# One modulation tile ahead of the last two w_2 slabs, gate columns on GpSimd, eight TensorE products taken out

### Which function is being tuned?

```python
c_act = silu(c)                                       # c: (1, 1024)
mod = (c_act @ w_mod + b_mod).reshape(1, 6, 1024)     # w_mod: (1024, 6144)
shift1, scale1, gate1, shift2, scale2, gate2 = mod    # along the axis of six
...
h = modulate(rmsnorm(x, g_ffn), shift2, scale2)
a, b = split(h @ w_13)                                # w_13: (1024, 5632)
x = x + gate2 * ((silu(a) * b) @ w_2)                 # w_2: (2816, 1024)
return rmsnorm(x, g_final)
```

### Which lines change?

The first of the last four modulation tiles is streamed ahead of w_2's slab of row tiles 18 and 19, so that slab and the one of row tiles 20 and 21 (the plain fp32 rows) come one place later. VectorE sums that tile right after its piece of row tiles 16 and 17. The bias of the last four gate columns is added by GpSimd in two instructions (three columns, then one), and VectorE's residual waits for them ahead of its first and its last tile. Eight 128x512 matmuls of TensorE, whose result nothing reads, are taken out.

```diff
@@ build
+        s_gate2 = sem("last_gate_columns_ready")
...
+        early_tile = slabs.index(("mod", LAST_MOD, 0, KP))
+        slabs.insert(slabs.index(("split", B_END - 1, KF - 2 * KP, KP)), slabs.pop(early_tile))
         slab_of = {(kind, b, k + i): n for n, (kind, b, k, rows) in enumerate(slabs) for i in range(rows)}
@@ gpsimd
             nc.gpsimd.tensor_copy(whole[:, :, 0:OWN], hidden[:, (B_DOWN - 1 - B_UP) % 2, :, :]).then_inc(s_wrow, 1)
+            for k0, k1 in ((KW, KD - 1), (KD - 1, KD)):
+                f = 5 * KD + k0
+                pool.wait_ge(s_mod, 5 * KD + k1)
+                nc.gpsimd.tensor_tensor(modc[:, 5, k0:k1], mod_sum[:, f:f + k1 - k0], vec[:, V_BMOD + f:V_BMOD + f + k1 - k0],
+                                        ALU.add).then_inc(s_gate2, 1)
             root(2, OWN)
@@ vector, residual
                     k = q * KW + i
+                    if b == B_END - 1 and k in (KW, KD - 1):
+                        dve.wait_ge(s_gate2, 1 if k == KW else 2)
@@ vector
             todo[B_END - 1, 3] = [(take, B_DOWN)]
+            todo[B_END - 1, KF // KP - 3] = [(mod_tiles, LAST_MOD, 0, 1)]
...
-            mod_tiles(LAST_MOD)
-            mod_columns(5, KW, KD)
+            mod_tiles(LAST_MOD, 1, MOD_TILES)
             take(B_END - 1)
@@ tensor
-
-            for i in range(2):
-                pe.wait_ge(s_mod, MOD_TILES * LAST_MOD + 2 + i)
-                for k in range(4):
-                    nc.tensor.matmul(ps[6][:, :], h2_hl[:, k, :], w_hi[:, k, 0:NB], start=True, stop=True)
             token_products(2, OWN, x2, KW, KD)
```

### What does the profiler show before the change?

How to read it: one execution, slowest core, us unless ns; L and a number is a source line. 1 busy time by engine, 2 the same in 40 slices (tenths; PEclk the granted TensorE clock), 3 DMA queues, 4 the chain that set the end, 5 groups by cost and what they waited for, 6 DMA issues and landing times.

```text
span 303.7 us, 2681 instructions; the slowest of 8 cores (301.5 to 303.7 us)
## 1 busy us (share of the span) xinstructions
PE 219.4 (72%) x870; PEld 149.2 (49%) x870; DVE 225.4 (74%) x316; ACT 149.0 (49%) x194; POOL 18.5 (6%) x29
## 2 busy tenths in 40 slices
PE   4140096697978928589986539459999989869783
PEld 1130043255353626478765428347877656536452
DVE  0668626647286678787877699799999988788875
ACT  3000335060330625447985523927998877877620
POOL 2010101000012010020003000300000000010000
PEclk9999999599895985758999958759999999999999
DMA  7999999999999999999999999999999999999941
GB/s 182 286 346 340 334 343 337 345 333 331 344 343 341 330 356 332 339 325 353 336 338 336 327 323 344 333 340 340 334 343 338 340 332 333 338 319 330 282 193 35
DMA packets 14848, 97.00 MB, mean 319 GB/s; under 512 B 1649, under 2 KB 1905, under 8 KB 4210
## 3 DMA queue, kind: packets, MB, share of 16 engines
q1 hardware_dynamic: 14832, 96.82, 95.2%
q10 hardware_dynamic: 2, 0.01, 0.0%
HBM read 96.56 MB, written 0.26 MB: 319 GB/s over the span
## 4 chain that ended last, share of the span: by engine, by line
DMA 39%; PE 23%; DVE 20%; issue 13%; SPq 2%; ACT 2%; POOL 1%; POOLq 0%; DVEq 0%; ACTq 0%
DMA raw<-in_w_in 29%; DVE w_lo L501 13%; PE bank L763 12%; DMA raw<-in_w 10%; PE bank L727 6%; PE bank L788 4%; DVE raw L464 2%; SPq L295 2%; ACT w_hi L377 1%; POOL rstd L332 1%; DVE part L576 1%; PE bank L821 1%; DVE hidden L591 0%; ACT L404 0%; DVE h_hl L507 0%
## 5 line engine op out<-in xcount | busy, mean ns | idle before, releaser
L501 DVE TENSOR_TENSOR w_lo<-raw,w_hi 128x1024 fp32r<-128x1024 f32 x117 | 140.4, 1230 | 43.5 <-ACT w_hi L377 42.8
L377 ACT ACTIVATE w_hi<-raw 128x1024 fp32r<-128x1024 f32 x117 | 120.2, 1053 | 81.2 <-DMA raw<-in_w_in 58.4
L763 PE MATMUL bank<-w_hi,h_hl 128*128 128x512 f32 x168 | 77.9, 463 | 26.2 <-DVE w_lo L501 22.9
L763 PE MATMUL bank<-w_lo,h_hl 128*128 128x512 f32 x168 | 72.0, 428 | 0.0
L464 DVE SCALAR_TENSOR_TENSOR raw<-raw,c_act 128x1024 f32<-128x1024 f32 x48 | 57.3, 1236 | 12.2 <-DMA raw<-in_w_mod 12.0
L763 PEld LDWEIGHTS bank<-w_hi,h_hl 128*128 128x128 f32 x168 | 35.1, 209 | 46.4 <-issue 21.7
L727 PE MATMUL bank<-raw,h 128*128 128x512 f32 x64 | 36.9, 741 | 24.7 <-DMA raw<-in_w_in 24.7
L763 PEld LDWEIGHTS bank<-w_lo,h_hl 128*128 128x128 f32 x168 | 35.4, 211 | 6.1 <-issue 0.2
L727 PEld LDWEIGHTS bank<-raw,h 128*128 128x128 f32 x64 | 15.1, 243 | 44.6 <-issue 39.3
L788 PEld LDWEIGHTS bank<-stack,halves 128*128 128x128 f32 x232 | 31.7, 201 | 4.7 <-ACT halves L393 2.4
L788 PE MATMUL bank<-stack,halves 128*128 128x64 f32 x232 | 31.0, 280 | 0.8 <-ACT halves L393 0.7
(11 more groups left out here) (109 smaller groups left out, 124.0 us busy)
## 6 DMA issues: line engine op xcount, KB each, us to landing
raw<-in_w SPq DMA_DIRECT2D x27, 1024.0 KB, 25.0
raw<-in_w_in SPq DMA_DIRECT2D x24, 1024.0 KB, 30.5
raw<-in_w_mod SPq DMA_DIRECT2D x22, 1024.0 KB, 28.4
raw<-in_w_p SPq DMA_DIRECT2D x6, 1024.0 KB, 30.9
raw<-in_w SPq DMA_DIRECT2D x12, 512.0 KB, 21.2
raw<-in_w_o SPq DMA_DIRECT2D x4, 1024.0 KB, 27.7
raw<-in_w_mod SPq DMA_DIRECT2D x4, 512.0 KB, 15.6
early<-in_early SPq DMA_DIRECT2D x1, 721.0 KB, 12.3
```

What stands on the lines that cost most here:

```text
L377: nc.scalar.activation(w_hi[:, (p - 1) % SPLIT_RING, 0:rows * NB], weight("split", b, k, rows), ACT.Copy)\
L501: nc.vector.tensor_tensor(w_lo[:, at_i, 0:rows * NB], weight("split", b, k, rows), w_hi[:, at_i, 0:rows * NB].bitcast(fp32), ALU.subtract) ...
L763: ins = nc.tensor.matmul(total[b % 2][:, :], stationary(b, k0 + k), w[:, at_i, k * NB:(k + 1) * NB], start=i == 0 and k == 0 and w is w_hi ...
```

### How fast was the old version?

| | |
|---|---|
| time, median of 3 runs | 303.45 us (303.42 to 303.5) |
| time of the profiled execution | 305.47 us |
| span of its slowest core (core 6) | 303.7 us |
| spans of the 8 cores | 301.5 to 303.7 us |
| HBM read | 96.56 MB, mean 319 GB/s |
| VectorE busy | 225.4 us (74%) |
| TensorE busy | 219.4 us (72%) |
| ScalarE busy | 149.0 us (49%) |
| GpSimd busy | 18.5 us (6%) |
| transfer engines' busy tenths, 40 slices | 7999999999999999999999999999999999999941 |

### What did the forecast say?

The end was taken as set by the last slabs' landing order and the work behind each. Landing at 290.5 plus 7.2 us starts the residual at 297.7 against 297.62, close to nothing: 303.4 us, range 302.8 to 304.0.

### Did it help?

The kernel now needs 1.1% more time.

| | before | changed |
|---|---|---|
| median of 6 runs each | 303.45 us | 306.89 us |
| ratio to before, 95% interval | | 1.0108 (1.009 to 1.0126) |
| profiled execution | 305.47 us | 306.94 us |
| span of its slowest core | 303.7 us (core 6) | 305.2 us (core 5) |

The change makes the kernel 1.1% slower, about 3.3 us. The profiled execution of before lay 2 us above its median, so the two spans differ by less than the times do. As means of the eight cores this point lies 3.0 us earlier in the profiled execution of the changed kernel (282.97 against 285.92 us), and the mean spans are nearly equal (302.3 and 302.5 us); the loss itself is read from the medians.

What follows compares the result with a forecast made beforehand.

Steps and rivals of the forecast that it cites:

- The step that failed: TensorE's side at the end: from its landing the last split piece needs 7.2 us to a combined block, as before.
- the wait (some 2.5 us): TensorE ahead of the last split piece's product: it waits some 2.5 us for the late piece.
- a slower chain: Product, plain rows and combining run a little slower, or the slab lands near 291.2: 304.2 us; slower kernel: chance 0.20.
- The term that was mis-sized: Landing of the last split piece: about half-way between 288.60 and 292.42, so at about 290.5 us, an estimate.
- VectorE was ready early: VectorE's end: three tiles done at 296.6, GpSimd's addition near 297.1, earlier than the combined block at 297.7 us.
- its free time of 1.6 us: TensorE's side ahead of the residual: some 1.9 us free before the change, given to VectorE's side.
- gain to be had on VectorE's side: VectorE's end: one tile (about 1.25 us) moves into its wait for data, and the bias addition (0.19 us) leaves it.
- The unread products: Eight products on TensorE at the end: on no path, their gap filled by the later chain; no time given.

### Why was the prediction wrong?

The forecast was 303.4 us, no change that matters, with a range to 304.0 us. The kernel took 306.89 us, 1.1% more.

**The main cause: TensorE's clock.** The changed order makes TensorE wait 3.03 us (mean of the cores; 4.07 us on the slowest) for the last split piece of w_2, where it waited 0.46 us. In the wait, on some cores just behind it, the granted clock falls from 1.00 to 0.50 (2.4 to 1.2 GHz), and the product of that piece and the plain fp32 rows, which stand right behind it on the path, run at the low level: 4.52 us to the copy of the result instead of 3.00 us as means, up to 5.57 us. Three runs show that this is the cause and not a companion. With twelve unread matmuls in the wait, the clock stayed at 1.00, the two took 2.96 us and the kernel 0.22% more than before, not 1.08%: 2.6 of the 3.3 us came back though the slab landed nearly as late (4.04 against 4.24 us behind that of tiles 16 and 17). With the order of before and one wait more for TensorE, its gap was 2.46 to 3.15 us, the clock fell likewise, and the kernel lost 2.9 us against the same kernel without that wait. With the order of before and the other parts of the change kept, it lost 0.14%. So the later slab is the smaller part of the loss. The profiled execution alone would not tell this: its slowest core got the slab 3.65 us later than the slowest core of before, of which 1.87 us were free, and took 2.2 us longer for product and plain rows, so the two look about equal there.

**The step that failed** said: from its landing the last piece needs what it needed before, 7.2 us to a combined block (7.12 us by its own rows). On the slowest core it needed 289.51 to 298.82, 9.3 us. The durations of the matmuls were read from rows at 2.4 GHz, behind a gap of at most 1.06 us on any core, and carried over behind a gap of 4 us. The prediction saw the wait (some 2.5 us) and named a slower chain as one way to a worse time, but its 304.2 us is the price of the late slab alone (291.2 + 7.2 = 298.4 us, 0.8 us behind the residual's start of before), so the slower chain stood in it at nothing. The trace of the kernel before had a price. At 74.55 us on core 6 four plain fp32 matmuls of the same form (128x512) follow a wait of 2.27 us; they take 3.65 us, where the four at the end take 1.88 us, and the granted clock falls to 0.51. Timeline of TensorE, and stretches:

```profile
74.55 3.65 PE L727 MATMUL bank<-raw,h 128*128 128x512 f32 x4 [2.27 <-DMA raw<-in_w_in]
```

```profile
72.00:74.00 2.00, 0.27 (x2) 0.00 (x0) 2.00 (x5) 0.00 (x0) 0.00 (x0) 1.00 0.96 340
74.00:76.00 2.00, 1.46 (x2) 0.83 (x3) 0.34 (x2) 0.00 (x0) 0.00 (x0) 0.64 1.06 319
76.00:78.00 2.00, 2.00 (x3) 0.68 (x2) 0.00 (x0) 0.00 (x0) 0.00 (x0) 0.51 0.97 365
```

The Trainium skill, "TensorE: Matmul & The Clock Gate", Part 1, section "Wait — 56ns, not 53.3ns?", states 426.7 ns between the starts of back-to-back matmuls of 512 columns with the array cold and 215.7 ns warm. The trace agrees at the low level (0.43 us behind the gap) and shows 0.23 us before the gap, a little more than the page has.

**The term that was mis-sized:** the last split piece was to land 1.9 us later, an estimate of half-way to the next slab. It landed 2.57 us later as a mean, 4.24 instead of 1.67 us behind the slab of tiles 16 and 17. In the kernel before, the slab that stood in this second place landed 3.3 us behind that of tiles 16 and 17, so a modulation slab put ahead of it costs about 0.9 us more than the w_2 slab that stood there. This 0.9 us lies at the moved slab itself: it landed 2.63 us behind that of tiles 16 and 17, where the w_2 slab in its place had landed 1.66 us behind, though it was issued no later (3.14 and 3.16 us behind it). Why was not settled. With the clock held up, this lateness less the free time of TensorE's side (2.37 - 1.56 us as means) is the largest of the terms behind the 0.65 us that were left.

**Right, but worth little:** VectorE was ready early, as forecast (tiles done at 295.7, GpSimd's additions at 296.0 on the slowest core), TensorE's side did become the one that ends last, and its free time of 1.6 us was used up.

**What no step saw: there was no gain to be had on VectorE's side.** Before, the last modulation slab landed at 296.1 us on core 6 (issued at 281.0, 15.1 us to landing), and VectorE began its last tile at 296.16. On all eight cores it began within 0.03 us of the last landing. The stream of slabs set that end, not the sum of four tiles, and taking one tile from behind it does not bring the last landing forward. It even came later: 10.0 us behind the slab of tiles 16 and 17 in the changed kernel, 9.0 us before. With the tile ahead of the plain rows only, the kernel took 1.0003 (0.9983 to 1.0022) of the time of before, and VectorE still began its last tile at the last landing. TensorE's side ended 1.23 us ahead of it there, so the clock plays no part in this.

**The unread products were not free to drop.** The prediction said that they were on no path. They kept TensorE's clock at 1.00 up to the root, whose product then took 0.43 us. With the order of before and without them it took 0.69 us on every core, and that kernel, which also has GpSimd's additions, lay 0.14% (0.4 us) above before. The two parts were not run apart, but the rows tell them from each other: as means, the residual began 1.39 us behind the start of the last tile instead of 1.47 us, which is GpSimd's part, and the leg from there to the final scaling, which holds the root, took 3.32 instead of 2.99 us.

### What carries over to other kernels?

When a change lengthens a wait of TensorE, do not carry its matmul durations over to the work behind that wait: read the granted clock behind gaps of that length elsewhere in the trace, and price the work at the level that follows. Put late what TensorE does not wait for, or keep it busy with work that is ready; here twelve matmuls that nothing reads were worth 2.6 us. And before taking work off an engine at the end of a stream, compare the start of its last piece with the last landing: where the two coincide, the engine is not the limit.

### What did the runs show of the hardware that was not expected?

Gaps of 2.5 to 4.1 us in TensorE's work ahead of the last product, on all eight cores of the kernel with the added wait and seven of the changed one, brought the granted clock down every time, and not always at once: with the added wait, core 0 came out of a gap of 2.46 us at full speed for the product (1.04 us) and fell during the plain rows (3.25 instead of 1.88 us), with TensorE busy. In the changed kernel core 4 did the same behind a gap of 2.90 us (1.05 us, then 3.25 us), and one more core of each kernel did too. Where the gap was at most 1.3 us, product and plain rows kept their 3.0 us. So the price of a gap is not seen in the first matmul behind it.

The last slabs land evenly spaced, 1.24 to 1.25 us apart as means, while nearly nothing is being moved. In the kernel before, core 6, the transfer engines were busy 0.31 and 0.11 of the time in the stretches from 292 and from 294 us, with 127 and 45 GB/s; yet the last two slabs of 512 KB landed only at 294.9 and 296.1 us. A busy share of 0.11 is fewer than two of sixteen engines: by this estimate the last one or two of them set the end of the stream, and the rate of the whole (320 GB/s from 290 to 292 us) says nothing of it.
